# First layer of a two-layer mixer: the two small rows of the delta rule as one product, and another order of work around the last eight gates

## The diff under test

The weights of the two small rows are laid out on the host in 208 columns, so that one run of 40 columns per step holds the `da` columns at its start and the `db` columns 32 further on. TensorE then makes both rows in one product into 40 partitions of the bank, instead of two into 8 partitions each. ScalarE reads `db` from partitions 32 to 39.

ScalarE does both SiLUs of the convolution before the first gate; in the loop over the gates it takes a bank before it rounds the next unit; exponential, logarithm and the exponential of `a_log` come after the last gate. VectorE, in the last third of the convolution, leaves out the rounding step between taps 0 and 1, and ahead of tap 2 does the next-to-last rounding, the minus-absolute-value of the row (`rows_abs`) and the last rounding; the running sum (`rows_decay`) moves from ahead of retention to behind its fourth head.

```diff
@@ memory
-        wdb = area(taken[0] + 8 * T1, 8, 16)
+        wdb = area(taken[0] + 8 * T1, 208)
@@ TensorE
             pe.wait_ge(S("wdb_loaded"), 16)
-            for j in range(2):
-                for k in range(DT):
-                    ins = nc.tensor.matmul(bank[2][0:8, j * T1:(j + 1) * T1], wdb[:, k, 8 * j:8 * j + 8], uT(k),
-                                           start=k == 0, stop=k == DT - 1)
+            for k in range(DT):
+
+                ins = nc.tensor.matmul(bank[2][0:40, 0:T1], wdb[:, 24 * k:24 * k + 40], uT(k), start=k == 0, stop=k == DT - 1)
             ins.then_inc(S("dbda_done"), 1)
@@ ScalarE
+            split_hi(28 + HALVES)
+            conv_silu(0)
+            conv_silu(1)
             for b in range(8):
-                split_hi(min(28 + b + HALVES, first_units))
                 take(rgate[:, b, :])
+                split_hi(min(28 + 1 + b + HALVES, first_units))
                 if b == 0:
                     act.wait_ge(S("dbda_done"), 1)
-                    nc.scalar.activation(rows[0:8, 0, :], bank[2][0:8, 0:T1], ACT.Sigmoid)
-                    nc.scalar.activation(rows[0:8, 1, :], bank[2][0:8, T1:2 * T1], ACT.Identity, bias=V("dt_bias", 0, 8))\
+                    nc.scalar.activation(rows[0:8, 0, :], bank[2][32:40, 0:T1], ACT.Sigmoid)
+                    nc.scalar.activation(rows[0:8, 1, :], bank[2][0:8, 0:T1], ACT.Identity, bias=V("dt_bias", 0, 8))\
                         .then_inc(S("row_y"), 1)
-                elif b == 3:
-                    act.wait_ge(S("row_abs"), 1)
-                    link(nc.scalar.activation(rows[0:8, 5, :], rows[0:8, 5, :], ACT.Exp))
-                    nc.scalar.activation(rows[0:8, 5, :], rows[0:8, 5, :], ACT.Ln, bias=1.0)
-                    nc.scalar.activation(sd[0:8, 0:1], V("a_log", 0, 8), ACT.Exp).then_inc(S("row_ln"), 1)
-                elif b in (5, 6):
-                    conv_silu(b - 5)
+            act.wait_ge(S("row_abs"), 1)
+            link(nc.scalar.activation(rows[0:8, 5, :], rows[0:8, 5, :], ACT.Exp))
+            nc.scalar.activation(rows[0:8, 5, :], rows[0:8, 5, :], ACT.Ln, bias=1.0)
+            nc.scalar.activation(sd[0:8, 0:1], V("a_log", 0, 8), ACT.Exp).then_inc(S("row_ln"), 1)
@@ VectorE, convolution
                 for n, tap in enumerate((0, 1, 2)):
-                    split_even(min(ahead + 2 * n + 2, first_units))
+                    if s < 2 or n == 0:
+                        split_even(min(ahead + 2 * n + 2, first_units))
+                    elif n == 2:
+                        split_even(first_units - 2)
+                        rows_abs()
+                        split_even(first_units)
                     for b in range(8):
...
-                    if s == 2 and tap == 1:
-                        rows_abs()
                 ins.then_inc(S("conv_done"), 1)
-            split_even(first_units)
-            rows_decay()
@@ VectorE, retention, in the loop over heads
+                if hd == 3:
+                    rows_decay()
@@ host
+    wdbda = np.zeros((P, 208), np.float32)
+    for k in range(DT):
+        wdbda[:, 24 * k:24 * k + 8] = two["w_in"][k * P:(k + 1) * P, O_DA:O_DA + 8]
+        wdbda[:, 24 * k + 32:24 * k + 40] = two["w_in"][k * P:(k + 1) * P, O_DB:O_DB + 8]
```

More of the change, by code:

```diff
@@ L47 @@
 ARENA = 31872
-AT_QK, AT_SCORES, AT_COLS = 14408, 20552, 26104
+AT_QK, AT_SCORES, AT_COLS = 14408, 20552, 26184
 AT_OM = 9824
@@ L691, in _ @@
                     sp.dma_start(con[:, first:], consts[:, first:]).then_inc(S("con_loaded"), 16)
-                    sp.dma_start(wdb, wdbda.rearrange("p (a b) -> p a b", a=8)).then_inc(S("wdb_loaded"), 16)
+                    sp.dma_start(wdb, wdbda).then_inc(S("wdb_loaded"), 16)
             for t in range(2):
@@ L3003 @@
         "decays": decay_table(),
-        "wdbda": two["w_in"][:, O_DB:O_DB + 16].reshape(DT, P, 16).transpose(1, 0, 2).reshape(P, DT * 16),
+        "wdbda": wdbda,
         "wlora": np.concatenate([a["rwkv_w2_2"][0], a["rwkv_a2_2"][0]], axis=0),
```

## What the kernel has to compute

```python
u = rmsnorm(h, g_mix[l])
proj = u @ w_in[l]
(rq, rk, rv, rgate, dq, dk_, dv_, dz, db, da, gate_r, gate_d) = jnp.split(proj, split_at, axis=-1)
...
y_ret = (jax.nn.silu(rgate) * ro) @ w_ret_br[l]
qkv = jax.nn.silu(causal_dwconv(jnp.concatenate([dq, dk_, dv_], axis=-1), dn_conv_w[l]))
...
g = -jnp.exp(dn_a_log[l]) * jax.nn.softplus(da.astype(jnp.float32) + dn_dt_bias[l])
beta = jax.nn.sigmoid(db.astype(jnp.float32))
do = gated_delta_chunkwise(cq, ck, cv, g, beta)
```

## Where the time went without the edit

| | |
|---|---|
| time, median of 3 runs | 1562.4 us (1561.64 to 1563.75) |
| the profiled execution's own time | 1561.25 us |
| its span in the trace | 1559.4 us |
| TensorE (PE) busy over the span | 1503.5 us, 96% |
| VectorE (DVE) busy | 985.0 us, 63% |
| ScalarE (ACT) busy | 842.2 us, 54% |
| chain that ended last | PE 86%, DVE 6%, ACT 5%, issue 2%, DMA 1% |
| mean granted TensorE clock | 0.994 |

### Its profile

The page is one execution under the profiler, slowest core; times in us unless marked ns, Lnnn a source line. Parts: engine busy times, 40 slices in busy tenths (PEclk is TensorE's granted clock), DMA queues, the critical chain, the costliest instruction groups (busy, mean ns, idle before and its releaser), DMA issues.

```text
span 1559.4 us, 26786 instructions
## 1 busy us (share of the span) xinstructions
PE 1503.5 (96%) x10524; PEld 1326.2 (85%) x10524; DVE 985.0 (63%) x1881; ACT 842.2 (54%) x2044; POOL 50.4 (3%) x28
## 2 busy tenths in 40 slices
PE   7999899999999999899899999999999999999997
PEld 7598777888889999788788889888898877789986
DVE  3367468454338886687777777777777413666764
ACT  3265433444237775546566666666666424555553
POOL 1143100000000000000000000000000000000000
PEclk9999999999999999999999999999999999999999
DMA  9364323121335555413110111101111035333331
GB/s 370 119 226 138 109 88 108 58 78 55 135 135 191 188 190 189 136 59 131 55 55 29 55 55 55 55 30 54 55 55 55 28 108 206 132 109 118 126 118 45
DMA packets 25820, 167.75 MB, mean 108 GB/s; under 512 B 3680, under 2 KB 5088, under 8 KB 6112
## 3 DMA queue, kind: packets, MB, share of 16 engines
q1 hardware_dynamic: 24512, 164.93, 30.1%
q10 hardware_dynamic: 1184, 1.11, 0.2%
HBM read 164.99 MB, written 1.05 MB: 106 GB/s over the span
## 4 chain that ended last, share of the span: by engine, by line
PE 86%; DVE 6%; ACT 5%; issue 2%; DMA 1%; DVEq 0%; SPq 0%; ACTq 0%
PE bank L747 8%; PE bank L748 8%; PE bank L749 8%; PE bank L731 5%; PE bank L1090 4%; PE bank L1073 4%; PE bank L878 3%; PE bank L824 3%; PE bank L1240 3%; PE bank L1224 3%; PE bank L1103 3%; PE bank L1075 2%; PE bank L1074 2%; PE bank L761 2%; PE bank L1217 1%
## 5 line engine op out<-in xcount | busy, mean ns | idle before, releaser
L660 DVE TENSOR_TENSOR ring_lo<-ring,w_hi_rw 128x1024 fp32r<-128x1024 f32 x117 | 142.7, 1222 | 38.8 <-ACT w_hi_rw L1504 37.6
L660 DVE TENSOR_TENSOR w_lo<-ring,w_hi 128x1024 fp32r<-128x1024 f32 x80 | 100.6, 1261 | 83.4 <-ACT w_hi L1504 82.4
L1504 ACT ACTIVATE w_hi_rw<-ring 128x1024 fp32r<-128x1024 f32 x117 | 122.6, 1051 | 51.9 <-PE bank L749 30.9
L1472 ACT ACTIVATE arena<-bank 128x272 f32<-128x272 f32 (+2 forms) x165 | 66.8, 406 | 129.5 <-PE bank L749 41.7
L1073 PE MATMUL bank<-x_hi,w_hi_rw 128*128 128x272 f32 x384 | 135.0, 352 | 0.1
L1504 ACT ACTIVATE w_hi<-ring 128x1024 fp32r<-128x1024 f32 x98 | 103.1, 1056 | 19.1 <-PE bank L749 15.0
L1075 PE MATMUL bank<-x_hi,ring_lo 128*128 128x272 f32 x384 | 110.8, 288 | 0.0
L1074 PE MATMUL bank<-x_lo,w_hi_rw 128*128 128x272 f32 x384 | 110.7, 288 | 0.0
L747 PE MATMUL bank<-u_hi,w_hi 128*128 128x256 f32 x320 | 90.8, 284 | 1.4 <-DVE w_lo L660 1.4
L748 PE MATMUL bank<-u_lo,w_hi 128*128 128x256 f32 x320 | 90.5, 283 | 0.0
L749 PE MATMUL bank<-u_hi,w_lo 128*128 128x256 f32 x320 | 90.5, 283 | 0.0
(11 more groups left out here) (487 smaller groups left out, 4307.0 us busy)
## 6 DMA issues: line engine op xcount, KB each, us to landing
ring<-wstream SPq DMA_DIRECT2D x151, 1024.0 KB, 4.9
con<-consts SPq DMA_DIRECT2D x1, 2400.0 KB, 15.1
h<-xT SPq DMA_DIRECT2D x1, 1024.0 KB, 6.1
arena<-wlora ACTq DMA_DIRECT2D x1, 1024.0 KB, 4.8
out<-arena SPq DMA_DIRECT2D x4, 256.0 KB, 2.5
arena<-decays SPq DMA_DIRECT2D x2, 384.0 KB, 5.4
gain_post<-gains SPq DMA_DIRECT2D x1, 512.0 KB, 5.7
arena<-decays SPq DMA_DIRECT2D x1, 256.0 KB, 5.6
```

Source lines behind the costliest of these rows:

```text
L660: ops.tensor_tensor(lo, whole, hi.bitcast(F32), ALU.subtract).then_inc(S(signal), 1)
L1472: nc.scalar.activation(out, bank[i % 2][rows_, 0:n], func, **kw).then_inc(S("proj_taken"), 1)
L1504: nc.scalar.activation(hi, whole, ACT.Copy).then_inc(S("w_hi_ready"), 1)
```

## On the chip

Change in run time: -0.47%.

The changed kernel takes 1555.73 us (median of 5 runs, 1553.72 to 1557.62) against 1563.72 us (1561.64 to 1564.09) for the kernel before on the same chips: ratio 0.9953, 95% interval 0.9941 to 0.9966. By the ratio, which is formed over all the runs, that is 7.3 us less, by the interval 5.3 to 9.2 us; the two medians are 8.0 us apart. 11.7 us were forecast. The gain is under two thirds of the forecast, and the time lies only just under the upper end of the stated range, 1556 us. The profiled execution took 1557.62 us (span 1555.8 us), one of the longer of the five; that of the kernel before had taken 1561.25 us, one of its shorter. So the spans of the two traces differ by less (3.6 us) than the medians.

A forecast was written before the change was run, and what follows sets the result against it. TensorE was taken to set the time in principle, held up by ScalarE around the last eight gate products. Gains of 12.2 us less 0.5 for a small wait gave 1562.4 - 11.7 = 1550.7 us, range 1547.5 to 1556.

The forecast's parts named there:

- The small rows in one product: Small product ahead of the gates on TensorE: 16 half-passes instead of 32 in 7.07 us, about 3.5 us less.
- The gap before the seventh gate and the low clock behind it: Eight gates on TensorE: 31.1 us where full clock needs 22.4; of the 8.7 us lost, nearly all expected back.
- What ended the gap: Idle 4.78 us before the product at 168.16: ScalarE, late after waiting for VectorE's row sums, rounded weights and took TensorE's bank.
- VectorE's remaining steps just in time, and the table loads hidden behind the gates: VectorE's two remaining roundings land just in time; three table loads and exponentials, about 5 us on ScalarE, fit before retention.
- a small wait: Allowance of 0.5 us given back from the summed gain of 12.2 us.
- The sum: Gain of 12.2 us from small product and gates, less 0.5, taken off the kernel's 1562.4 us: 1550.7 us.

## Looking back

### Why the forecast gain was too large, though its mechanism held

The stretch meant here runs on TensorE from the first product of the two small rows to the first score product of retention, in the profiles: 38.2 us before, 26.8 us after the change, 11.4 us less. A gate here is one of the eight blocks of products between the two.

- **The small rows in one product: -3.5 us forecast; right.** The product went from 32 half-passes in 7.07 us to 16 in 3.65 us. With the product and its layout alone the stretch took 34.2 us, 4.0 less, but the whole kernel stayed at ratio 0.9993 (0.9984 to 1.0002): 1.2 us were lost ahead of the stretch to the layout, as told below, and the rest of the difference was not resolved.
- **The gap before the seventh gate and the low clock behind it: 8.7 us to regain; right, and this is the main cause of the outcome.** ScalarE worked in program order and stood 2.60 us waiting for VectorE's row before the exponential, so it rounded the seventh gate's weights late, from 165.65 us; TensorE idled 4.78 us and then ran at a granted clock of 0.50, the 1.2 GHz level. With the new order alone (two products, old layout) the stretch took 29.6 us, 8.6 less, and the kernel's ratio was 0.9956 (0.9942 to 0.9971), nearly all of the measured 0.9953. The Trainium skill, page "TensorE: Matmul & The Clock Gate", section "HAM oscillation — how this bites in real kernels", states that waits between groups of products can put the clock back to its lower level, so that what follows starts slowly; the trace agrees here: the 4.78 us of idle time were followed by a stretch at 0.50, and with the gap gone the stretch stood at 1.00.
- **What ended the gap: read partly wrong, without harm to the sum.** The prediction had TensorE wait for the rounding and for the bank. The bank was free at 166.96 us; the last to come was VectorE's subtraction of the rounded weights, at 168.01, for the product at 168.16. And what ScalarE had waited for was the row's minus-absolute value, not its running sum.
- **VectorE's remaining steps just in time, and the table loads hidden behind the gates: right.** No product among the gates waits after the change; three table loads and the small functions ran from 167.1 to 172.0 us and delayed no product. Of the 0.5 us allowed for a small wait 0.2 was seen: a wait in retention for VectorE's decay was 1.34 us instead of 1.14.
- **It was not one part of the order.** With only the exponentials moved behind the gates (and the running sum on VectorE behind the fourth head), the old gap vanished, but the eighth gate waited 2.32 us for GpSimd's last subtraction, which took 6.49 us instead of 2.58, and the clock fell once more: 3.9 of 8.6 us were regained. With the rest of the order and the exponentials left in place it was 6.5 us. The prediction took the reordering as a whole and did not price its parts.
- **The sum took the stretch's gain for the kernel's. This is the step that failed.** It put at nothing whatever the change does outside the stretch: 12.2 us for the stretch, less 0.5 for a wait, became 11.7 us for the kernel. The stretch gained 11.4, but the kernel only 7.3 us (5.3 to 9.2). Two terms were missing, and together they bring the 12.2 down to 8.6 us.
  - *The moved buffers, 1.9 us, shown.* The wider weights of the small rows push the buffers of the low activations and of the rounded weights 80 columns on. That stretches each split product of the first layer from 0.117 to 0.120 us, and a block of 24 from 2.80 to 2.88 us. Over the 24 convolved blocks ahead of the small rows, where the forecast had not looked, TensorE came 1.2 us later in every kernel with these buffers moved (1.9 us of slower products, less some 0.7 where a wait for VectorE is gone), and in the eight gates 0.6 us were added. With only the buffers moved the kernel before got slower, ratio 1.0014 (1.0003 to 1.0026). With the changed kernel's buffers moved on to 128 columns from their old place, the blocks were back at 2.80 us, the first score came 1.9 us sooner, and the kernel stood at ratio 0.9934 (0.9921 to 0.9947), 10.3 us faster than before (8.3 to 12.4). That interval holds the forecast of 11.7.
  - *The low clock on work that no wait hides, near 260 us: 1.7 us, seen but not isolated.* Ten filling products of the kernel before ran at the low clock in time in which TensorE would have waited for VectorE anyway. In the changed kernel they ran at full clock, the wait followed, and the low clock fell on the work behind it: 8.0 us for a stretch of 6.3. So the changed kernel's lead, 10.1 us at the first score, was 8.3 us behind this stretch, within what was measured. The new order alone showed the same; the changed kernel with its buffers at 128 columns did not.
  - *What is left open.* At its end the changed kernel's profile was only 3.6 us ahead. Most of the rest went near 722 us and near 1302 us, where twelve products took 5.78 us instead of 2.99 behind an equal idle time of 2.81 us. This cannot be put down to the change: with only the buffers moved, and with one product alone, TensorE still had the old gap and ran at 1.2 GHz at both places too, and of eight kernels profiled only the kernel before had full clock at both. Its profiled execution was a quick one, 1561.25 us, in a range of 1560.7 to 1566.8 us over 23 runs. Each kernel was profiled once, so what the low clock takes from a median is not known.

The time of 1555.73 us lies inside the stated range of 1547.5 to 1556, but by 0.3 us and by terms that the sum did not have; that much was luck.

### What to carry to other kernels

When one engine serves a pipeline in program order, look for the instruction at which it waits for a third engine, and move that instruction behind the work that TensorE needs. Then look at every other producer in the same stretch, since another may take its place: here GpSimd did, with a wait of 2.32 us, when only the exponentials were moved. A change that widens a buffer also moves all buffers behind it: compare the spacing of products ahead of the change too, and pad if it moved. Follow the lead in the trace beyond the stretch that was changed before taking it for the kernel's gain. And before calling a low-clock stretch an effect of the change, look for it in the profiles of kernels that lack the change.

### What the runs showed of the hardware that was not expected

- The place of the operands sets the spacing of the products. With the buffers at their first place, or 128 columns (512 bytes) on, the split products came every 0.117 us; 80 columns (320 bytes) on, every 0.120 us. A block of 24 took 2.88 us in all three kernels with the 80 columns (changed kernel, buffers moved alone, one product alone), and 2.80 us in the kernel before, in the new order alone, and at 128 columns. Which of the operands it is, and what address rule, was not tried.
- A subtraction of 128x1024 on GpSimd takes 2.4 to 2.7 us in most cases of the first 170 us, and took 6.49 us where VectorE ran a subtraction and eight taps of 128x256 across it; the taps took 3.24 us. Elsewhere it was the taps that stretched: in the changed kernel eight took 5.40 us with a GpSimd subtraction of 2.54 us inside them. The Trainium skill, page "SBUF — State Buffer", section "Who interferes with whom", states that a VectorE instruction with two inputs in SBUF contends with a GpSimd instruction that reads SBUF. The trace agrees in direction; no run here isolates it.
- The same idle time of 2.81 us ahead of the same twelve products was followed by full clock in one profile, that of the kernel before (2.99 us), and by the 1.2 GHz level in the other seven (4.47 to 5.78 us).
